# Layer 0 of a two-layer encoder: the attention bias loaded into the projection's ring, value rows stored by SyncE, modulation in 512-column products, head squares by ScalarE

## The edit

The projection's ring of weights lives until the end of layer 0. When the last value product has been made, SyncE loads bias and lambda parameters into it, still in `ab_project`, then stores the values there, and the wait for these stores moves to the end of SyncE's `attention` program. GpSimd masks the bias in `ab_project`. ScalarE loads the tables of Exp and Sqrt ahead by a one-element activation. A modulation product covers two rows of weights at a time: four products of 512 columns take the place of eight of 256, their halves are summed in the turn, which has 16 products a slab for 32. The head squares and their sums are made by 20 ScalarE activations inside `attention`, three units late, and `ab_merge` starts with one square root over all tiles. The output weights go into the same ring; `headsel` is made in layer 1.

```diff
 # setup: the same product and turn for the two early slabs
-        mrow = g.sb("mrow", [P, EARLY, 256], c)
+        mrow = g.sb("mrow", [P, EARLY, 512], c)
...
-def mod_product(g, pe, out, row, k):
-    for q in range(4):
-        last = pe.matmul(out[32 * q:32 * q + 32], g.sc[:, k, :], row[:, 256 * q:256 * q + 256],
-                         start=(k == 0), stop=(k == KT - 1))
+def mod_product(g, pe, out, rows, k):
+    for odd in range(2):
+        for half in range(2):
+            q = 32 * (2 * odd + half)
+            last = pe.matmul(out[q:q + 32], g.sc[:, k + odd, :], rows[:, odd, 512 * half:512 * half + 512],
+                             start=(k == 0), stop=(k == KT - 2))
     return last
+def mod_rows_of(out):
+    return out.rearrange("r (q j) -> r j q", j=KT)
+def mod_columns(mrow):
+    return mrow.rearrange("r (j q) -> r j q", j=KT)
 def mod_turn(g, pe, out, mrow):
     for j in range(KT):
-        for q in range(4):
-            last = pe.matmul(out[32 * q:32 * q + 32, 2 * j:2 * j + 2], mrow[:, j::KT], g.sel[:, q, :],
+        for half in range(2):
+            last = pe.matmul(out[64 * half:64 * half + 64, 2 * j:2 * j + 2], mrow[:, 64 * j:64 * j + 64], g.sel[:, half, :],
                              start=True, stop=True)
 # ab_project, SyncE, after the last weights and the bias rows
+                sp.wait_ge(v_prod, 10)
+                rel_rows = g.bias_rows.tensor
+                sp.dma_start(a.bias[:, :, 512:TW], bass.AP(rel_rows, 512, [[1, P], [RELS, 12], [1, TW - 512]])
+                             ).then_inc(a.near_in, 16)
+                sp.dma_start(a.lamp, I["ab_lambda"].rearrange("a g d -> a (g d)").to_broadcast([P, 256]).rearrange(
+                    "p (g d) -> p g d", g=4)).then_inc(a.lam_in, 16)
+                sp.dma_start(a.bias[:, :, 0:512], bass.AP(rel_rows, 0, [[1, P], [RELS, 12], [1, 512]])
+                             ).then_inc(a.far_in, 16)
+                for i in range(10):
+                    ab, tt = divmod(i, 5)
+                    t0, m = TILES[tt]
+                    sp.wait_ge(v_out, i + 1)
+                    dst = VOUT[ab][0][t0:t0 + m, :] if tt < 4 else VOUT[ab][1]
+                    sp.dma_start(dst, a.v[0:m, tt, ab * 512:(ab + 1) * 512]).then_inc(a.v_stored, 16)
 # ab_project, ScalarE
+                act.activation(a.warm[:], g.epsv[:], ACT.Exp).then_inc(preset, 1)
...
-                for i in range(10):
-                    ab, tt = divmod(i, 5)
-                    t0, m = TILES[tt]
-                    act.wait_ge(v_out, i + 1)
-                    dst = VOUT[ab][0][t0:t0 + m, :] if tt < 4 else VOUT[ab][1]
-                    act.dma_start(dst, a.v[0:m, tt, ab * 512:(ab + 1) * 512]).then_inc(v_stored, 16)
-                act.wait_ge(v_stored, 160)
 # ab_project, GpSimd, between the key stores and the wait for them
+                pool.wait_ge(a.near_in, 16)
+                pool.memset(a.bias[CH:P, :, TW - CH:TW], MASKED).then_inc(a.masked, 1)
+                pool.wait_ge(a.masked, 1)
+                pool.memset(a.ss[:], 1.0).then_inc(a.ss_set, 1)
 # attention, SyncE: the three loads go; after the last modulation chunk
+                sp.wait_ge(a.v_stored, 160)
 # attention, ScalarE
+                def square_heads(i):
+                    tt, h = UNITS[i]
+                    n = TILES[tt][1]
+                    if h >= 4:
+                        return
+                    if n_squared[i] >= 1:
+                        act.wait_ge(squared, n_squared[i])
+                    act.wait_ge(o_out, i + 1)
+                    act.wait_ge(a.ss_set, 1)
+                    act.activation(square[0:n], a.otok[0:n, tt, h * P:(h + 1) * P], ACT.Square,
+                                   accum_out=a.ss[0:n, tt, h:h + 1]).then_inc(squared, 1)
...
-                            act.activation(mrow[:], mod_bank, ACT.Copy).then_inc(mrow_out, 1)
+                            act.activation(mod_columns(mrow[:]), mod_rows_of(mod_bank), ACT.Copy).then_inc(mrow_out, 1)
...
+                    if i >= 3:
+                        square_heads(i - 3)
+                act.wait_ge(squared, 20)
+                act.activation(a.warm[:], g.epsv[:], ACT.Sqrt).then_inc(lam_exp, 1)
 # ab_merge, VectorE
+                dve.wait_ge(std_done, 1)
+                step(dve.reciprocal(ss[:, :, 8:12], ss[:, :, 4:8]))
                 for tt, (t0, n) in enumerate(TILES):
-                    o = a.otok[0:n, tt, 0:512]
-                    step(dve.tensor_tensor(sq[0:n, tt % 2], o, o, ALU.mult))
-                    dve.tensor_reduce(ss[0:n, tt, 0:4], sq[0:n, tt % 2].rearrange("p (h d) -> p h d", h=4), AX,
-                                      ALU.add).then_inc(ss_done, 1)
...
-                for tt, (t0, n) in enumerate(TILES):
-                    dve.wait_ge(std_done, tt + 1)
-                    step(dve.reciprocal(ss[0:n, tt, 8:12], ss[0:n, tt, 4:8]))
                     o = a.otok[0:n, tt, 0:512].rearrange("p (h d) -> p h d", h=4)
                     dve.tensor_tensor(o, o, ss[0:n, tt, 8:12].unsqueeze(2).to_broadcast([n, 4, P]), ALU.mult
                                       ).then_inc(norm_done, 1)
 # ab_merge, ScalarE
-                for tt, (t0, n) in enumerate(TILES):
-                    act.wait_ge(ss_done, tt + 1)
-                    act.activation(ss[0:n, tt, 4:8], ss[0:n, tt, 0:4], ACT.Sqrt, bias=g.epsv[0:n], scale=1.0 / P
-                                   ).then_inc(std_done, 1)
+                act.activation(ss[:, :, 4:8], ss[:, :, 0:4], ACT.Sqrt, bias=g.epsv[:], scale=1.0 / P).then_inc(std_done, 1)
 # layer 0
+            a.ring = g.sb("ring", [P, 2, KT, 512], c)
+            in_ring = a.ring[:].rearrange("p s k n -> p (s k n)")
+            a.bias = in_ring[:, 0:12 * TW].rearrange("p (h t) -> p h t", h=12)
+            a.w_out = in_ring.rearrange("p (k n) -> p k n", k=KT)
```

More of the change, by code:

```diff
@@ L95, in __call__ @@
         self.eng.wait_ge(self.sem, self.n)
-N_CONSTS = 14
+N_CONSTS = 13
 TQ = T // 4
@@ L113, in fixed @@
     g.halves = g.sb("halves", [P, P])
-    g.headsel = g.sb("headsel", [4, 4, P])
     g.flip = g.sb("flip", [P, P])
@@ L128, in setup @@
     g.sc = g.sb("sc", [P, KT, 32], early)
-    g.sel = g.sb("sel", [P, 4, 2], early)
+    g.sel = g.sb("sel", [P, 2, 2], early)
     g.bmod = g.sb("bmod", [P, 2, 6, KT], early)
@@ L166, in _ @@
                 step(pool.memset(g.sel[:], 0.0))
[L167 to L171, removed]
+                for odd in range(2):
+                    step(pool.affine_select(out=g.sel[:], in_=g.sel[:], compare_op=ALU.not_equal, fill=1.0, base=-64 * odd,
+                                            pattern=[[-32, 2], [-1, 2]], channel_multiplier=1))
                 step(pool.memset(g.flip[:], 0.0))
@@ L207, in _ @@
                 for i in range(EARLY):
-                    for k in range(KT):
+                    for k in range(0, KT, 2):
                         if k % 4 == 0:
                             pe.wait_ge(slab_in[i][k // 4], 16)
-                        last = mod_product(g, pe, g.ps[:, 2 + i, 0:256], slab[:, i, k], k)
+                        last = mod_product(g, pe, g.ps[:, 2 + i, 0:512], slab[:, i, k:k + 2], k)
                     last.then_inc(mod_done, 1)
@@ L232, in _ @@
                     dve.wait_ge(mod_done, i + 1)
-                    dve.tensor_copy(mrow[:, i], g.ps[:, 2 + i, 0:256]).then_inc(mrow_out, 1)
+                    dve.tensor_copy(mod_columns(mrow[:, i]), mod_rows_of(g.ps[:, 2 + i, 0:512])).then_inc(mrow_out, 1)
                 for i in range(EARLY):
@@ L247, in square_sum @@
     return last
-def mod_product(g, pe, out, row, k):
-    for q in range(4):
-        last = pe.matmul(out[32 * q:32 * q + 32], g.sc[:, k, :], row[:, 256 * q:256 * q + 256],
-                         start=(k == 0), stop=(k == KT - 1))
-    return last
+def mod_product(g, pe, out, rows, k):
+    for odd in range(2):
+        for half in range(2):
+            q = 32 * (2 * odd + half)
+            last = pe.matmul(out[q:q + 32], g.sc[:, k + odd, :], rows[:, odd, 512 * half:512 * half + 512],
+                             start=(k == 0), stop=(k == KT - 2))
+    return last
+def mod_rows_of(out):
+    return out.rearrange("r (q j) -> r j q", j=KT)
+def mod_columns(mrow):
+    return mrow.rearrange("r (j q) -> r j q", j=KT)
 def mod_turn(g, pe, out, mrow):
     for j in range(KT):
-        for q in range(4):
-            last = pe.matmul(out[32 * q:32 * q + 32, 2 * j:2 * j + 2], mrow[:, j::KT], g.sel[:, q, :],
+        for half in range(2):
+            last = pe.matmul(out[64 * half:64 * half + 64, 2 * j:2 * j + 2], mrow[:, 64 * j:64 * j + 64], g.sel[:, half, :],
                              start=True, stop=True)
@@ L367, in ab_project @@
         k_stored = [g.sem("k_stored0"), g.sem("k_stored1")]
-        cache_in, v_in, v_stored, rows_out = (g.sem(x) for x in (
-            "cache_in", "v_in", "v_stored", "rows_out"))
```

(64 more changed lines are left out.)

2 lines of the change are left out of this document (removed).

## The program it belongs to

```python
def modulation(c, w_mod, b_mod):
    m = jax.nn.silu(c) @ w_mod + b_mod
    return jnp.split(m[:, None, :], 6, axis=-1)
...
    p = jax.nn.softmax(jnp.where(visible, s + bias, -jnp.inf), axis=-1)   # group A: 4 heads, two maps each
    a = p[0] - lam * p[1]
    return jnp.einsum('bhqk,bkhe->bqhe', a, v.astype(jnp.float32))
...
def ab_merge(oa, ob, head_g, w_out, lam_init, dtype):
    oa = rms_norm(oa, head_g) * (1.0 - lam_init)                           # per head, over 128 columns
    o = jnp.concatenate([oa.reshape(Bn, T, A_WIDTH), ob.reshape(Bn, T, B_WIDTH)], axis=-1).astype(dtype)
    return o @ w_out
```

## Baseline

| | before |
|---|---|
| median of 3 runs | 2490.27 us (2480.21 to 2497.25) |
| profiled execution: time, span | 2503.88 us, 2502.1 us |
| mean granted TensorE clock | 0.935 |
| TensorE busy | 2274.8 us (91%) |
| VectorE / ScalarE busy | 722.5 us (29%) / 478.9 us (19%) |
| TensorE busy in 260-280, 280-300, 300-320 us | 11.52, 3.39, 17.15 us of 20 |
| VectorE busy in 300-320, 340-360, 400-420, 460-480 us | 18.93, 6.90, 18.99, 5.25 us of 20 |
| granted clock in 280-300, 340-360, 400-420, 460-480 us | 0.50, 0.58, 1.00, 0.50 |
| first part of the bias, issue to landing | 5.2 us |
| second part of the bias, issue to landing | 14.0 us |
| output weights `w`, issue to landing | 12.7 us |

### Profiler output for the unedited kernel

How to read it: one execution, slowest core, us unless ns; L and a number is a source line. 1 busy time by engine, 2 the same in 40 slices (tenths; PEclk the granted TensorE clock), 3 DMA queues, 4 the chain that set the end, 5 groups by cost and what they waited for, 6 DMA issues and landing times. The chain is left out here.

```text
span 2502.1 us, 40278 instructions
## 1 busy us (share of the span) xinstructions
PE 2274.8 (91%) x16541; PEld 1222.4 (49%) x16541; DVE 722.5 (29%) x1674; ACT 478.9 (19%) x1036; POOL 224.6 (9%) x267
## 2 busy tenths in 40 slices
PE   6999599988899999999977989879899999999996
PEld 4874265577533333333364776559643333333346
DVE  2452358333311111111154122452511111111116
ACT  2120234212311111111102212110411111111111
POOL 0000100001111111111100000000111111111110
PEclk8999689689999999999988999889899999999997
DMA  7310576412799999999873240030589999999967
GB/s 264 112 43 26 187 250 219 156 68 82 315 398 395 413 409 398 390 395 396 312 286 78 68 51 17 1 101 1 212 332 395 411 404 419 365 392 409 385 207 302
DMA packets 163684, 629.70 MB, mean 252 GB/s; under 512 B 45312, under 2 KB 55328, under 8 KB 113836
## 3 DMA queue, kind: packets, MB, share of 16 engines
q1 hardware_dynamic: 133868, 548.81, 57.2%
q0 software_dynamic: 28384, 76.08, 7.8%
q10 hardware_dynamic: 1248, 2.23, 0.2%
HBM read 593.40 MB, written 62.87 MB: 262 GB/s over the span
## 5 line engine op out<-in xcount | busy, mean ns | idle before, releaser
L1503 PE MATMUL ps<-early_slots,hgT 128*32 128x512 f32 x3328 | 467.9, 608 | 31.3 <-issue 27.5
L1503 PE MATMUL ps<-late_slots,hgT 128*32 128x512 f32 x2688 | 422.3, 601 | 8.9 <-issue 8.0
L1503 PEld LDWEIGHTS ps<-early_slots,hgT 128*32 128x32 f32 x3328 | 128.3, 112 | 262.8 <-issue 256.7
L1519 PE MATMUL ps<-early_slots,hidT 128*32 128x512 f32 x1664 | 232.7, 595 | 1.8 <-DVE y L1638 1.8
L1631 DVE SCALAR_TENSOR_TENSOR hidq<-ps,gate,silu 128x256 f32<-128x256 f32 x94 | 45.4, 483 | 595.2 <-ACT silu L1595 588.1
L1519 PE MATMUL ps<-late_slots,hidT 128*32 128x512 f32 x1344 | 210.7, 595 | 1.0 <-DVE hidT L1663 1.0
L1503 PEld LDWEIGHTS ps<-late_slots,hgT 128*32 128x32 f32 x2688 | 111.8, 111 | 193.1 <-issue 186.0
L1595 ACT ACTIVATE silu<-ps 128x256 f32<-128x256 f32 x92 | 35.2, 383 | 834.0 <-PE ps L1503 834.0
L1360 POOL DMA_INDIRECT hg<-h_rows,from_row x92 | 93.2, 1013 | 938.5 <-DVE gate L1626 897.4
L1638 DVE COPY y<-ps 128x512 f32<-128x512 f32 x92 | 63.6, 691 | 338.9 <-PE ps L1519 338.9
L428 PE MATMUL ps<-hT,ring 128*128 128x272 f32 x512 | 122.7, 399 | 3.7 <-DMA ring<-in_ab_w_in_dram 3.7
(11 more groups left out here) (369 smaller groups left out, 2570.6 us busy)
## 6 DMA issues: line engine op xcount, KB each, us to landing
early_slots<-in_exp_w_dram SPq DMA_DIRECT2D x234, 1024.0 KB, 14.9
late_slots<-in_exp_w_dram SPq DMA_DIRECT2D x150, 1024.0 KB, 14.6
modw<-in_w_mod_dram SPq DMA_DIRECT2D x40, 1024.0 KB, 5.1
early_slots<-y_pairs SPq DMA_DIRECT2D x20, 1024.0 KB, 18.2
ring<-in_ab_w_in_dram SPq DMA_DIRECT2D x6, 2048.0 KB, 8.8
late_slots<-y_pairs SPq DMA_DIRECT2D x12, 1024.0 KB, 19.3
slab<-in_w_mod_dram SPq DMA_DIRECT2D x4, 2048.0 KB, 19.7
ring<-in_c_w_in_dram SPq DMA_DIRECT2D x4, 2048.0 KB, 10.9
```

The lines of the kernel that those rows point to most:

```text
L1503: last = pe.matmul(flat(UP)[UNIT * j:UNIT * j + UNIT, :].rearrange("p (a n) -> p a n", a=2), hgT[:, k, UNIT * j:UNIT * j + UNIT], w13[slot ...
L1519: last = pe.matmul(flat(Y[half])[UNIT * j:UNIT * j + UNIT, :], hidT[:, k, UNIT * j:UNIT * j + UNIT], w2[slots[j]][:, k, half * 512:half * ...
```

## A guess before measuring

TensorE was taken as busy for 91% of the span, with two seams in layer 0 where nothing hides its waits. The terms 16 + 6 - 1 + 6 + 1 = 28 us led from 2490.3 to about 2462 us, range 2445 to 2478.

## Measured

Change in run time: -0.76%.

| | before | after |
|---|---|---|
| median, 14 runs each | 2490.68 us (2480.21 to 2503.88) | 2471.77 us (2464.43 to 2493.61) |
| ratio after / before | | 0.9924, 95% interval 0.9903 to 0.9944 |
| profiled execution: time, span | 2503.88 us, 2502.1 us | 2493.61 us, 2491.9 us |
| mean granted TensorE clock of that execution | 0.935 | 0.930 |

The kernel is 18.9 us faster by the medians (0.56% to 0.97%). Each of the two profiled executions is the slowest of its 14 runs, so the two profiles are compared stretch by stretch, not by their ends.

A forecast was written before the change was run, and what follows sets the result against it.

The forecast's parts named there:

- faster by over 1%: Whole kernel: the outcome of a gain above 1%, chance 0.58, against 0.38 for within 1% and 0.04 for slower by over 1%.
- Entry: Entry to attention, layer 0: without waits for value stores and bias, about 20 us less, minus 4; about 16 us stay.
- the 4 us: Entry to attention: taken off because the 14.0 us bias load runs beside key stores, whose double buffer VectorE waits for.
- the 20 us: Entry to attention: block opens near 277 us, addition needing the second bias part some 2.5 us later; about 20 us less.
- Modulation: Inside attention: same columns, half the products and turns; 6 us saved of 52.6 + 13.9 us, where TensorE sets the pace.
- Squares on ScalarE: Inside attention: ScalarE has room for the 20 squares; 1 us charged.
- exit: Exit from attention: output product starts some 13.5 us after the block's start instead of 20; 6 us less.
- Setup: Setup: gains perhaps 1 us.
- The feared way to the other side: Entry and attention: key stores stretched by 14 us, squares delaying exponentials, lower clock taking another 20 us; about 2500 us.

## Looking back

### Why the prediction was right, and its gain half as large again as the measured one

The forecast was 2462 us, 28 us less than before; measured were 2471.77 us, 18.9 us less, inside the range of 2445 to 2478. The outcome that it held likeliest, faster by over 1%, did not come: the gain is 0.76% (0.56% to 0.97%). The main cause of the gain is the entry to attention: with the bias loads and value stores put back to their old places, and all else as changed, the kernel took 2485.78 us, 0.9997 of before (0.9974 to 1.0021), where the whole change gives 0.9924 (0.9903 to 0.9944).

**Entry, predicted 16 us, traced 8.3.** The forecast was that attention no longer waits for the value stores and the bias, 20 us, less 4 us because the 14 us bias load would run beside the key stores. The waits went as it said: before the far addition, the first that needs the second part of the bias, 5.47 us of VectorE's wait for the load became 0.22 us for TensorE; ScalarE no longer waits for value stores; and the far addition follows the opening of attention by 2.4 us, as forecast (2.5). The term that was mis-sized is the 4 us. The keys go through two buffers, so each copy waits for a store. 256 KB stores that took 2.4 us took 6.8 us while the bias was loading, and copies that were spread over 14.6 us before are spread over 26.3 us. That is 11.7 us, and attention opened at 287.6 us instead of near 277. Two runs show the chain. With ten key buffers in place of two the copies' starts span 6.3 us and the far addition comes 13.2 us earlier after the first key copy than in the changed kernel, 21.5 us earlier than before, so the 20 us were there to be had. With the value stores moved into attention the first key stores still took 6.7 us, so it is the bias load that slows those; the copies' spread fell by 2.9 of the 11.7 us, which is the part of the value stores. From the first key copy to the far addition there were 42.5 us before and 34.2 after.

What the Trainium skill says on this, in "DMA: Bandwidth & Descriptors", section "Issuing engines are not separate DMA queues": transfers started from different engines run on the same 16 DMA engines and interleave. The trace agrees: the key stores are issued by GpSimd and the bias load by SyncE, and the stores took 6.8 instead of 2.4 us while the load was landing.

**Modulation, predicted 6 us, none found in the traces.** The step that failed is that fewer products and turns would cost TensorE less. At the full clock a 512-column record took 133 ns and two 256-column ones 136; a slab's 16 turns took 1.1 us and 32 narrow ones 1.2, each wide one loading 64 columns instead of 32. In these traces the columns count, not the instructions. The prediction had said that columns need not get cheaper, and then counted 6 us all the same. At equal clock attention was as long with either form, to about 1 us. The times alone don't settle it: a kernel with the wide modulation alone took 0.9995 of before (0.9963 to 1.0027), which does not exclude 6 us, and the changed kernel with the narrow form put back took 2477.78 us, 6.0 more by the medians, with overlapping intervals (0.9917 to 0.9963 against 0.9903 to 0.9944).

**Squares on ScalarE, predicted cost 1 us, none seen; exit, predicted 6 us, traced 5.3.** At equal clock attention is as long with the 20 squares as without, but a cost of 1 us is at the limit of what that comparison can tell. At the exit the time from attention's last operation to the output product fell from 20.7 to 15.35 us; with the squares put back alone it was 20.35 us and the kernel took 2480.23 us, 0.9962 of before (0.9933 to 0.999). The product now waits for its weights, as the prediction allowed.

**Setup, predicted 1 us, not settled.** The projection began at 46.3 us against 48.0 in the two profiles, but at 48.1 in another kernel with the same setup.

The traced terms, 8.3 + 5.3 = 13.6 us and a little from setup, stand against 18.9 us by the medians, whose interval begins at 0.56% or 13.9 us. The differences of the kernels with one part put back add up to more (by their medians 14.0, 8.5 and 6.0 us); by the widths of the ratios' intervals each is uncertain by 6 us or more. I don't claim where the last microseconds lie, and that the total came as near to the forecast as it did owes something to time that no term of the sum accounts for. Two places are likely. One is attention's clock, which in these profiles moves the time more than any part of this change: attention took 217.1 us at a mean granted clock of 0.76 and 186.0 at 0.91 in kernels whose attention is the same from the far addition on. That also explains why the two profiles, read end to end, hide the gain: the far addition came 9.9 us earlier and attention ended at the same 507.1 us. The other is the work from the start of the output product to the end of the span, which takes 1974.2 us in the profile of before, 1969.4 in that of after, and from 1964.0 to 1974.0 in the seven kernels that have all or part of the change, though these run the same code there.

The feared way to the other side, key stores stretched and a lower clock together, was half real: the stretch came, at 11.7 us, and did not eat the whole gain. The clock in attention was lower in the profile of after than in that of before (0.76 against 0.81), but the other kernels with the changed entry range from 0.83 to 0.88, so that the change lowers it isn't shown.

### What to carry to other kernels

Before a load is moved ahead, look at what else is moving then, and above all at stores that free one of only two buffers: here a 3 MB load made 256 KB stores nearly three times as slow, and the engine that waited for the buffers was on the path. Halving the number of matmuls at the same number of streamed columns saved TensorE nothing that the traces show, in stretches where it works through them back to back. And compare a stage between two profiles only at equal granted clock: here one line of length over clock told apart 0 and 6 us, which 12 timed runs could not, though not differences of less than about 1 us.

### What the runs showed of the hardware

The granted clock fell to its lower level of 1.2 GHz in the middle of attention with next to no idle time of TensorE around it. In the changed kernel's profile it is 0.50 between 420 and 460 us, with TensorE busy for 20.00 us in each stretch of 20, and 0.66 in the 20 us before that, with 19.55 busy; the one idle time there is 0.45 us, just ahead of the fall (timeline of after, then windows view, columns as above):

```profile
405.30 0.43 PE L677 MATMUL ps<-ident,hT 32*128 32x32 f32 x5 [0.45 <-DVE otok L846]
```

```profile
400.00:420.00 20.00, 19.55 (x113) 10.27 (x115) 10.66 (x31) 8.38 (x31) 0.00 (x0) 0.66 0.45 160
420.00:440.00 20.00, 20.00 (x104) 9.60 (x97) 5.90 (x15) 5.86 (x21) 0.00 (x0) 0.50 0.49 171
440.00:460.00 20.00, 20.00 (x81) 9.59 (x82) 5.77 (x17) 4.83 (x15) 0.00 (x0) 0.50 0.44 158
```

The records themselves are slower there: 48 of the modulation's 512-column records took 11.6 us between 420 and 460 us, 242 ns each, against 133 ns at the full clock.

```profile
L253 PE MATMUL ps<-modw,sc 128*32 128x512 f32 x48 | 11.6, 1062 | 0.0
```

The page "TensorE: Matmul & The Clock Gate" of the Trainium skill, section "Part 1: The HAM clock gate", has the clock fall in idle and rise with activity. This stretch, busy by the record and at the lower clock, doesn't fit that alone; besides modulation it holds the small turns, values and scores of single heads. What makes the clock fall is not shown. The times of one kernel go with the clock: the 14 runs of the changed kernel go from a span of 2462.7 us at a mean clock of 0.947 to 2491.9 us at 0.930. Whether that difference lies in attention isn't shown.
